# Feature-major rewrite of a hybrid decoder block: gates and state-space output inside the attention steps

### What does this kernel compute?

```python
mod = silu(c) @ w_ada + b_ada            # 2048 x 12288
sh1, sc1, g1, sh2, sc2, g2 = split(mod, 6)
h = rmsnorm(x, norm1_g) * (1 + sc1) + sh1
q, k, v, u, gate_a, gate_s = split(h @ w_in + b_in)     # widths 1024, 256, 256, 512, 2048, 2048
attn = sliding_window_attention(q, k, v, sinks, bias)   # 16 heads of 64, 4 key/value heads, window 128
y = s5_ssm(u, ...)                       # x_t = A x_{t-1} + B u_t, y = Re(C x) + D u; 32 groups x 64 complex states
z = gelu(y); z = z * sigmoid(z @ w_glu + b_glu)
merged = sigmoid(gate_a) * (attn @ w_attn_proj) + sigmoid(gate_s) * (z @ w_ssm_proj)
x = x + g1 * (merged @ w_out)
h2 = rmsnorm(x, norm2_g) * (1 + sc2) + sh2
x = x + g2 * (square(relu(h2 @ w_ff1)) @ w_ff2)         # 2048 -> 8192 -> 2048
return rmsnorm(x, final_g)
```

### Which lines change?

A new program for the same result. All activations keep features on partitions and tokens along the free axis, from the load of `x` (laid out so by the host, tokens of a 128-block in a fixed permutation, eight interleaved groups of 16) to the output. What it does, by part:

- The sum of squares of a norm is taken over partitions by a float32 matmul with ones (`sums`), and the reciprocal root is spread back over partitions by a matmul with a diagonal (`spread`). There are no transposes of activations and no `rowb`.
- `w_out` and `w_ff2` are used as the stationary operand like all other weights; per-channel factors are then per-partition scalars, and the residual add is one operation.
- Modulation: the vector is the stationary operand (32 equal columns), weights stream 512 wide, 8 matmuls per 1024 KB tile; 16 tiles before the first pass, 32 tiles within it.
- The prefix is 8 units of 256 tokens, only `u`, with the norm's factor applied after the projection; its recurrence is a tree, and that of a main pass is a hardware scan on rotated values.
- The attention steps of a main pass hold also the 64 groups of gate projections (16 matmuls each) and the state-space output and GLU. Sigmoids are taken as tanh.
- All weights pass through one ring of 5 slots, 1024 KB each, laid out by the host so that a partition's part is contiguous.
- The keys are projected once (2 column tiles, not 8) and copied into a tile whose halves are zero. The position bias is, as before, added to the scores by a matmul with the identity; it now covers both heads of a step at 512 columns.

```diff
 IN_SPECS = {
-    "x": [TOK, D], "xp": [TOK, D], ...
-    "w_ada": [D, 6 * D], ... "w_in": [D, 6144], ... "w_ff1": [D, 4 * D], "w_ff2": [4 * D, D],
+    "x": [8, 128, 16, 256], "xp": [8, 128, 16, 256], "xl": [128, 16, 128], "cst": [128, NCST], "par": [128, NPAR],
+    "bg": [128, 17, 256], "w_ada": [6, 8, 128, 4096], "w_q": [4, 128, 4096], "w_k": [128, 4096], "w_v": [128, 4096],
+    "w_u": [2, 128, 4096], "w_ga": [8, 128, 4096], "w_gs": [8, 128, 4096], "w_glu": [128, 2048], "w_m": [8, 128, 3072],
+    "w_o": [8, 128, 4096], "w_1": [32, 128, 4096], "w_2": [4, 8, 128, 4096],
 }
...
+    ring = [buf("ring%d" % i, RING + 8192 * i, [128, 16, 256], BF16) for i in range(NSLOT)]   # NSLOT = 5
...
+        def sums(tag, src, n, key=None):
...
+            for i in range(n):
+                for k in range(parts):
+                    lo = (k * n + i) * 128
+                    mm = t.matmul(pb[6][:, i:i + 1], lhsT=src[:, lo:lo + 128], rhs=ones_f[:, 0:1], start=k == 0, stop=k == parts - 1)
...
+        def spread(tag, src, n, by):
...
+            t.matmul(pb[7][:, 0:n * 128], lhsT=ones_f[:], rhs=src[:, 0:n, :].rearrange("p a b -> p (a b)"), start=True, stop=True)...
...
+        def ada(sec, n, b):
...
+            for kk in range(2):
+                for i4 in range(4):
+                    mm = t.matmul(pb[b][32 * i4:32 * i4 + 32, :], lhsT=cs32[:, 2 * n + kk, :], rhs=ring_a[i][:, kk, i4 * 512:(i4 + 1) * 512], ...)
...
+            for s_ in range(66):
+                if s_ < 64:
+                    nb, hp_ = s_ // 8, s_ % 8
...
+                    b = 2 + s_ % 2
+                    fill(b, (a_p, (p, s_)))
+                    t.matmul(pb[b][:], lhsT=q[p][:, hp_, nb * 128:(nb + 1) * 128], rhs=kz[:, hp_ // 4, :, nb * 128:nb * 128 + 256],
+                             start=True, stop=False)
+                    mm = t.matmul(pb[b][:], lhsT=identb[:], rhs=biasm[:, hp_, :, :].rearrange("p a b -> p (a b)"), start=False, stop=not first)
...
+                if s_ in UNIT_C:      # 8 of the steps: state-space output, 8 or 4 FIR matmuls and 32 of 32 output columns
...
+                if s_ in GLU:         # 8 of the steps: 4 matmuls of the GLU
...
+                if s_ < 64:
+                    T, mc, hf = s_ // 4, (s_ % 4) // 2, s_ % 2
+                    i = tile(("g", p, T))
+                    fill(s_ % 2, (d_g, (p, s_)))
+                    for kc in range(16):
+                        mm = t.matmul(pb[s_ % 2][:], lhsT=ring[i][:, kc, mc * 128:(mc + 1) * 128], rhs=h[p][:, kc, hf * 512:(hf + 1) * 512],
+                                      start=kc == 0, stop=kc == 15)
+                    mm.then_inc(mm_g.sem, mm_g.up((p, s_)))
+                if 1 <= s_ < 65:
+                    sj = s_ - 1
+                    t.wait_ge(a_p.sem, a_p.at((p, sj)))
+                    t.wait_ge(d_pd.sem, d_pd.at((p, sj)))
+                    fill(4, (a_pt, (p, sj)))
...                                   # 4 matmuls pr x dgt, 128 wide
+                if s_ >= 2:
...
+                    t.wait_ge(a_pt.sem, a_pt.at((p, sj)))
...                                   # 2 matmuls vT x pT, 256 wide
+                if p == 0:
...
+                    if s_ in ADA_Y:   # 20 of the steps: one modulation tile
+                        ada(*ADA_Y[s_], 7)
...
-                        for q_, (n, wt, k0, src) in enumerate(((8, s3, 0, qb), (16, s1, 0, h), (4, s3, 8, zf), (16, s2, 0, h))):
...                                   # merge: 8 + 4 matmuls remain of 44
+                    for kc in range(8):
+                        mm = t.matmul(pb[b][:], lhsT=ring_m[i][:, kc, ms], rhs=q[p][:, kc, cols], start=kc == 0, stop=kc == 7)
...
+                    for kc in range(4):
+                        mm = t.matmul(pb[b + 1][:], lhsT=ring_m[i][:, 8 + kc, ms], rhs=zf[p][:, kc, cols], start=kc == 0, stop=kc == 3)
...
     # ScalarE, one attention step
+                    for e2 in range(2):
...
+                        ins = a.activation(out=pr[i][:, e2, :], in_=pb[2 + i][:, e2 * 256:(e2 + 1) * 256], func=AF.Exp,
+                                           bias=st[i][:, e2:e2 + 1], scale=1.0, accum_out=st[i][:, 2 + e2:3 + e2])
...
+                    a.activation(out=pT[i][:].rearrange("p a b c -> p (a b c)"), in_=pb[4][:], func=AF.Copy)...
...
+                    a.activation(out=pb[s_ % 2][:], in_=pb[s_ % 2][:], func=AF.Tanh, bias=(hga if T < 8 else hgs)[:, m:m + 1], scale=0.5)...
...
     # VectorE, one attention step
+                    kept(v.reduce_max(out=st[i][:, 6:8], in_=pb[2 + i][:].rearrange("p (e n) -> p e n", e=2), axis=mybir.AxisListType.X))
...
+                    ts((mg if T < 8 else gs)[p][:, m, hf * 512:(hf + 1) * 512], pb[s_ % 2][:], 0.5, M, 0.5, A)...
...
     # VectorE, scan of a main pass
+            for pair in range(16):
+                rb = rho[:, pair:pair + 1].to_broadcast([128, 128])
+                kept(v.tensor_tensor_scan(out=Zr[:, pair, :], data0=rb, data1=U1[:, pair, :], initial=ini[:, 0, pair:pair + 1], op0=M, op1=A))
+                kept(v.tensor_tensor_scan(out=U2[:, pair, :], data0=rb, data1=Zi[:, pair, :], initial=ini[:, 1, pair:pair + 1], op0=M, op1=A))
...
     # VectorE, after w_ff2
-                        tt(tw[:], pb[4 + it2 % 4][:], rowb[:, cols], M).then_inc(d_tw.sem, d_tw.up((ps, gq, cb, t8)))
-                        v.wait_ge(d_tw.sem, d_tw.at((ps, gq, cb, t8)))
-                        tt(acc[:, t8, cols], acc[:, t8, cols], tw[:], A).then_inc(d_f2.sem, d_f2.up((ps, gq, cb, t8)))
+                    xv = x1[p][hf][:, :, m, :]
+                    stt(xv, pb[MB["f2", p, gq, ig]][:].rearrange("p (k n) -> p k n", k=2), mo(5)[:, m:m + 1], xv, M, A)...
```

More of the change, by code:

```diff
@@ new lines @@
+MB = mlp_banks()
+ADA_Y = {}
+for _T in range(16):
+    for _s in ([4 * _T + 1, 4 * _T + 3] if _T % 4 == 3 else [4 * _T + 1]):
+        _a = len(ADA_Y)
+        ADA_Y[_s] = ((2, 4, 3)[_a // 8], _a % 8)
+ADA_LAST = {s: v[0] for s, v in ADA_Y.items() if v[1] == 7}
+UNIT_C = {3 + 2 * n: (n // 2, 1 - n % 2) for n in range(8)}
+GLU = {20 + n: (n // 2, n % 2) for n in range(8)}
+ADA_M = {1: 4, 3: 5, 5: 6, 7: 7}
+ADA_WO = {3: 0, 9: 1, 13: 2, 18: 3, 26: 4}
+ADA_F1 = {4: 5, 22: 6, 26: 7}
+XROUND = 6
+LATE = (range(0, 3), range(3, 6), range(6, 9), range(9, 12), range(12, 16))
@@ L47, in up @@
         self.counts[key] = self.n
+        self.all["steps"] += 1
+        self.all["step_of"][self.name, key] = self.all["steps"]
         return by
     def at(self, key):
[L51 to L70, removed]
+        return self.counts[key] if self.all["known"] else self.counts.get(key, 1)
 def emit(counts):
@@ L96, in emit @@
[L96 to L105, removed]
@@ new lines, in emit, with c_, p_, p3 @@
+    uni = lin("uni", [128, 2, 16], F32)
+    eps_t = lin("eps", [128, 1], F32)
+    rt = [lin("rt%d" % i, [128, 4], F32) for i in range(2)]
+    rinvx = lin("rinvx", [128, 8], F32)
+    def c_(name):
+        lo, hi = CST_AT[name]
+        return cst[:, lo:hi]
+    def p_(name):
+        lo, hi = PAR_AT[name]
+        return par[:, lo:hi]
+    def p3(name):
+        return p_(name).rearrange("p (g q) -> p g q", q=16)
+    identf = c_("identf")
+    sel = c_("sel")
+    def mo(sec):
+        return mod[:, 16 * sec:16 * sec + 16]
@@ new lines, in ada @@
+        def ada(sec, n, b):
+            i = tile(("ada", sec, n))
+            if n == 0:
+                fill(b, (d_mod, sec))
+            for kk in range(2):
+                for i4 in range(4):
+                    mm = t.matmul(pb[b][32 * i4:32 * i4 + 32, :], lhsT=cs32[:, 2 * n + kk, :], rhs=ring_a[i][:, kk, i4 * 512:(i4 + 1) * 512],
+                                  start=n == 0 and kk == 0, stop=n == 7 and kk == 1, skip_group_check=True)
+            mm.then_inc(mm_ada.sem, mm_ada.up((sec, n)))
@@ new lines, in ada_cols @@
+        def ada_cols(sec, b):
+            i = slot_of["ada", sec, 7]
+            t.wait_ge(a_row.sem, a_row.at(sec))
+            for s_ in range(4):
+                mm = t.matmul(pb[b][:, s_ * 4:(s_ + 1) * 4], lhsT=rowsb[i][:, s_ * 128:(s_ + 1) * 128], rhs=sel, start=True, stop=True)
+            mm.then_inc(mm_col.sem, mm_col.up(sec))
+        def sums(tag, src, n, key=None):
+            t.wait_ge(d_add.sem, d_add.at((tag, 16 // (4 // n) - 1) if key is None else key))
+            fill(6, (a_rt, tag))
+            parts = 4 // n
+            for i in range(n):
+                for k in range(parts):
+                    lo = (k * n + i) * 128
+                    mm = t.matmul(pb[6][:, i:i + 1], lhsT=src[:, lo:lo + 128], rhs=ones_f[:, 0:1], start=k == 0, stop=k == parts - 1)
+            mm.then_inc(mm_sum.sem, mm_sum.up(tag))
@@ new lines, in k_group, with v_group @@
+        def k_group(p, a, hf):
+            i = tile(("k", p))
+            cols = slice(hf * 512, (hf + 1) * 512)
+            proj(("k", p, a, hf), ((a_k, (p, a, hf)), (d_k, (p, a, hf))), 512, lambda kc: ring[i][:, kc, a * 128:(a + 1) * 128],
+                 lambda kc: h[p][:, kc, cols], lambda o: o[:])
```

(188 more changed lines are left out.)

2518 lines of the change are left out of this document (1288 added, 1230 removed).

### Where does the old version spend its time?

One profiled execution on the slowest core, in us unless ns is written; L12 is line 12 of the kernel. 1 busy time (PEld: TensorE's weight loads), 2 busy tenths in 40 slices (PEclk: granted clock), 3 DMA queues, 4 the chain that ended last, 5 costly groups with the idle time before them and its releaser, 6 DMA issues.

```text
span 5274.6 us, 57773 instructions; the slowest of 8 cores (5223.5 to 5274.6 us)
## 1 busy us (share of the span) xinstructions
PE 3613.1 (69%) x20021; PEld 1781.3 (34%) x20320; DVE 1933.1 (37%) x4776; ACT 954.5 (18%) x2105; POOL 409.9 (8%) x375
## 2 busy tenths in 40 slices
PE   0134277541259975999999487540399759999997
PEld 0022233331224432444444243320244324444443
DVE  3723311667322233223232302678422332322324
ACT  0044131530011104000101232520011031001011
POOL 0010121110010000000000031100000000000000
PEclk9986688555579987999999787555699879999998
DMA  9232555049365261445445554000463523444543
GB/s 151 61 114 68 79 79 50 1 71 154 71 82 72 40 126 29 68 80 80 73 71 80 146 65 45 1 17 24 52 80 44 118 43 64 80 67 78 80 76 108
DMA packets 454394, 381.53 MB, mean 72 GB/s; under 512 B 138976, under 2 KB 443104, under 8 KB 443744
## 3 DMA queue, kind: packets, MB, share of 16 engines
q0 software_dynamic: 438416, 281.56, 39.0%
q1 hardware_dynamic: 15696, 96.25, 5.3%
HBM read 636.26 MB, written 23.07 MB: 125 GB/s over the span
## 4 chain that ended last, share of the span: by engine, by line
PE 59%; DVE 14%; DMA 13%; issue 7%; ACT 6%; POOL 1%; DVEq 0%; ACTq 0%; SPq 0%; POOLq 0%
PE pb L802 17%; PE pb L813 17%; PE pb L760 12%; DMA wsl<-w_ada 6%; PE pb L784 4%; PE pb L590 4%; DVE yt L1034 2%; ACT junk L837 2%; DVE stat L1305 1%; DMA wsl<-w_out 1%; ACT ptile L921 1%; PE pb L603 1%; PE pb L613 1%; DMA ws<-w_sp 1%; ACT xh L844 1%
## 5 line engine op out<-in xcount | busy, mean ns | idle before, releaser
L813 PE MATMUL pb<-wsl,hid 128*128 128x512 bf16 x4016 | 881.1, 379 | 19.5 <-DVE hid L1026 15.3
L802 PE MATMUL pb<-mg,wsl 128*128 128x512 bf16 x4012 | 884.2, 380 | 5.2 <-issue 0.9
L813 PEld LDWEIGHTS pb<-wsl,hid 128*128 128x128 bf16 x4096 | 400.2, 98 | 500.4 <-issue 19.0
L802 PEld LDWEIGHTS pb<-mg,wsl 128*128 128x128 bf16 x4096 | 401.6, 98 | 486.4 <-issue 5.8
L1026 DVE TENSOR_TENSOR tmpw<-pb,rowb 128x512 f32<-128x512 f32 x320 | 221.4, 692 | 680.2 <-PE pb L813 519.9
L760 PE MATMUL pb<-h,ws 128*128 128x512 bf16 x2008 | 462.1, 380 | 2.1
L1026 DVE TENSOR_TENSOR hid<-rl 128x512 bf16<-128x512 f32 x256 | 177.3, 692 | 714.6 <-ACT rl L1007 714.6
L1007 ACT ACTIVATE rl<-pb 128x512 f32<-128x512 f32 x256 | 152.8, 597 | 1411.2 <-PE pb L802 1411.2
L579 PE MATMUL pb<-identb,xh 128*128 128x128 bf16 x768 | 76.9, 281 | 474.8 <-ACT xh L844 473.3
L760 PEld LDWEIGHTS pb<-h,ws 128*128 128x128 bf16 x2048 | 201.0, 98 | 243.7 <-issue 3.7
L548 PE MATMUL pb<-cs,wsl 128*128 128x1 bf16 x1536 | 44.2, 165 | 289.9 <-DMA wsl<-w_ada 260.5
(11 more groups left out here) (246 smaller groups left out, 4000.3 us busy)
## 6 DMA issues: line engine op xcount, KB each, us to landing
wsl<-w_ff POOLq DMA_DIRECT2D x64, 2048.0 KB, 14.7
wsl<-w_ada POOLq DMA_DIRECT2D x24, 2048.0 KB, 25.5
ws<-w_in POOLq DMA_DIRECT2D x32, 1024.0 KB, 13.8
wsl<-w_in POOLq DMA_DIRECT2D x8, 2048.0 KB, 28.6
xst<-xp SPq DMA_DIRECT2D x16, 1024.0 KB, 6.0
wsl<-w_in POOLq DMA_DIRECT2D x64, 256.0 KB, 9.6
xst<-x SPq DMA_DIRECT2D x16, 1024.0 KB, 8.7
acc<-x SPq DMA_DIRECT2D x16, 1024.0 KB, 18.0
```

Source lines behind the costliest of these rows:

```text
L802: mm = t.matmul(pb[b][:], lhsT=slotD[i][:, kc, mc * 128:(mc + 1) * 128], rhs=mg[:, kc, half * 512:(half + 1) * 512], start=kc == 0, stop=k ...
L813: mm = t.matmul(pb[b][:], lhsT=hid[:, kc, t8 * 128:(t8 + 1) * 128], rhs=slotD[i][:, kc, :], start=kc == 0, stop=kc == 15)
```

### How fast was the old version?

| what | value |
|---|---|
| time, median of 3 (range) | 5290.97 us (5287.74 to 5328.56) |
| the profiled execution's own span | 5274.6 us, slowest of 8 cores (5223.5 to 5274.6) |
| TensorE matmul busy | 3613.1 us (69%), 20021 instructions |
| VectorE busy | 1933.1 us (37%), 4776 instructions |
| ScalarE busy | 954.5 us (18%) |
| GpSimd busy | 409.9 us (8%) |
| DMA moved | 381.53 MB, 72 GB/s on average |
| chain that ended last | PE 59%, DVE 14%, DMA 13%, issue 7%, ACT 6% |

### What happened to the run time?

New time over old: 0.6916, so faster.

The new program takes 3663.43 us (median of 4; fastest 3662.62) against 5309.77 us (fastest 5287.74): a ratio of 0.6916, 95% interval 0.6887 to 0.6944, or about 1627 us less (5290.97 less 3663.43). In some executions of most kernels here the cores of one die show a lower granted clock and take longer; times are compared without these, and as the profiled execution here is one of them, its trace is read on core 0, which spans 3664.8 us.

A forecast was written before the change was run, and what follows sets the result against it. TensorE was to set the pace: two passes 3070 us, work outside them 375, scan bubbles 80, other modulation tiles 56, tail 35, sum 3616; with 75 for small waits 3690 us, range 3480 to 3960.

The forecast's parts named there:

- Large matmuls cost 0.220 us each when dense, 6528 per pass: TensorE in a main pass: 6528 large matmuls at 0.220 us when dense, 1437 us per pass.
- Gates fill the waits of the attention steps and keep the clock near 1 in them: Attention steps: 1024 gate matmuls per pass move into the 64 steps; dense gates keep the granted clock near 1.
- TensorE sets the step, at 4.4 us: Attention step: 20 matmuls, 4.4 us, outlast ScalarE's four operations of 0.6 us and VectorE's work, so TensorE should set it.
- Scan bubbles of 80 us: Outside the matmul work of the passes: 80 us in all allowed for bubbles at the scan.
- Modulation at the start, norms, prefix units and tree: 375 us: Outside the passes: modulation weights to 165 us, norms about 60, eight prefix units at about 13 each, tree 50; 375 us.
- 32 modulation tiles within the passes, 56 us: Modulation tiles not done at the start: 32 tiles at 8 matmuls each, 56 us.
- 75 us for small waits: Allowance over the whole kernel: 75 us for small waits, added to the sum of 3616 us.
- Against it: one weight ring whose loads follow one another: Weight loads: 258 tiles through five slots, 13.8 us each one behind another, 3560 us, hidden only if loads overlap.
- the slow case: Attention steps starve with extra modulation loads, 21 us a tile, nothing overlapped: about 5400 us; chance of slower 0.02.

### Why the time fell by 31%, and where the prediction was right and wrong

The time forecast was 3690 us, with a range of 3480 to 3960; it came to 3663 us, against 5291 before.

**The main cause, shown.** No single part makes the 31%. The largest that was isolated is the place of the gate projections: in the changed kernel each attention step also holds 16 of their matmuls. With the 64 gate groups of a pass behind the attention steps, all else kept, the kernel took 4125 us: 462 of the 1627 us saved, 28%. The steps take as long with the gates (346 us) as without (344 us), since TensorE waits in them for the softmax chain: with nothing else in the steps, at 4.86 us each, it waited 188 of 311 us for one ScalarE copy. Three more parts were measured alone: the scan's short form 160 us, the modulation tiles within the steps 101 us, the place of the state-space output 82 us. With all four undone the kernel took 4398 us, so together they give 735 us, 45% of the gain (one by one they add up to 805).

The 462 us are measured against a bare loop that the rewrite itself had made slower, 4.86 us a step and not the old 3.6. Against the kernel before, attention and merge with the gates took 586 us of the last pass (240 and 346) and now take 430 (346 and 84), the state-space output included: 156 us a pass, not 231.

**The rest, seen in the traces but not isolated.** Some 890 us lie elsewhere, of which the stages account for about 840. Of these the start up to the first attention step gave 278 us (prefix in units, no transposes, no padded key projection), the start of the last pass 156, the two stretches between `w_out` and feed-forward 155 (they held row building, transposes and a norm; now that norm runs within the matmuls of `w_out`). The others are twice their figure in the last pass: the new form of the state-space output about 170, the state input and scan 140 (168 us against 98 with the old scan; the masked copies are gone and there are seven rounds, not eight), the merges about 78 (346 us against 223 for the gates plus 84). The bare steps gave 140 us back: 310 us a pass and not 240. Which change within a stage gave its share was not tested.

Point by point:

- *Large matmuls cost 0.220 us each when dense, 6528 per pass.* Right: the feed-forward of 4096 took 894 to 900 us (0.218 to 0.220), the merge of 384 took 84 to 86, `w_out` 113 to 116. The Trainium skill, "TensorE: Matmul & The Clock Gate", section "Back-to-back issue gap", gives columns over 2.4 GHz plus 2.5 ns for an isolated gap, 216 ns at 512 columns, and about 131 ns for a sustained stream of pairs of weight load and matmul. Each of these matmuls had its own weight load, and the trace shows 218 ns: it agrees with the first figure within 2%, and not with the second.
- *Gates fill the waits of the attention steps and keep the clock near 1 in them.* Right: 0.99, against 0.50 in bare steps. These are the levels 2.4 and 1.2 GHz. The gates paid twice: they filled the waits, and the attention's own matmuls ran at the higher level, 1.15 us a step and not 1.86. The Trainium skill, "TensorE: Matmul & The Clock Gate", section "Loop structure matters more than you think", says that matmuls kept back to back stay at the fast clock; the trace agrees.
- *TensorE sets the step, at 4.4 us.* Right in the main, but too short, and for a reason that does not carry. With gates and nothing else a step took 309/64 = 4.83 us; TensorE was busy 288 of the 309 us and waited 19 for the ScalarE copy. With state-space output and GLU, put at 40 us and measured at 37, the steps took 346 us in the last pass for a predicted 321. The prediction set TensorE's work against the busy times of ScalarE and VectorE, one engine at a time. The bare steps show what that misses: at most 2.0 us of work on any engine, but 4.86 us a step, since each engine's order ties the others into one chain. That the chain was about as long as TensorE's work with gates, so that it added little, was luck.
- *Scan bubbles of 80 us.* Too large: TensorE waited 9.5 and 9.9 us. The query projections cover more than was assumed.
- *Modulation at the start, norms, prefix units and tree: 375 us.* Too small; but for the modulation its terms were put without a row. With the pass's own projections and half of the bubbles the forecast put the first step at about 528 us; it came at 618. The modulation end was met (168 us for 165). Norms and waits up to the first prefix unit took about 111 us, not 60 (167 us to 335, less about 56 for the projections of keys, values and `u`); in 35 us of them TensorE waited while VectorE built rotation tables, a load of the prefix tokens took 15 us, and their norm was summed. From there to the first attention step it took about 226 us, not 154 (282 us, less 56 for the query projections): eight units of about 15 us, not 13; the tree 66 us, not 50, as TensorE waited 41 us for the first one, which stands ahead of the next unit's norm, and 25 us for the second; and 38 us, of them 16 for the prefix's state input, that had no term. Against that, the 40 us of bubble did not come.
- *32 modulation tiles within the passes, 56 us.* Too large: a tile's eight matmuls took 0.55 us together and not eight times 0.220, so 32 tiles are about 18 us. The prediction took matmuls of 32 output columns for full ones.
- *75 us for small waits.* It paid for other errors, and that 3690 lies within 27 us of the result is in part luck. The start came 90 us late and the last pass's steps took 25 us more; against that, the last pass's projections with their bubble took 21 us less, the two feed-forward stages with their modulation about 29 less, the first pass's steps with theirs 8 less, and no more small waits were left for the 75 us.
- *Against it: one weight ring whose loads follow one another.* Did not happen. The loads overlapped: a 1024 KB tile of the feed-forward landed in 8.9 us (median; a 2048 KB one in 14.7 before), a gate tile in 9.6 to 10.2 (tiles of the same matrix in 13.8 before), and TensorE waited for weights only ahead of the first pass, 91 us, for the modulation. The 21 us a tile of the slow case came from no row; of the weight loads of this size only the four of `w_u` had so long a median (21.2 us, core 0), and TensorE did not wait for them.

### What carries over to other kernels?

Where a chain of small operations over several engines sets the pace of a loop, look for dense independent TensorE work of the same phase and put it into the loop in pieces of about the length of the chain's wait: here 3.5 us of gates a step against a wait of 3.0 us made 223 us per pass all but free, and the granted clock of the loop rose from 0.50 to 0.99. Other sizes of piece were not tried. To say what such a loop costs, walk once round it in program order for each engine, and do not compare sums of busy time: a copy behind three exponentials and one PSUM bank made a step of 4.86 us out of 2 us of work on each engine. Removing operations of an engine that is not waited for (the second VectorE operation of the feed-forward) gave nothing here, but shortening work that is waited for (the scan) gave nearly all of what it saved, 80 us a pass, until the query projections covered the rest.

### What did the hardware show that was not expected?

- Small matmuls that use 32 rows or 32 columns of the array overlapped: 64 of 32 rows and 128 columns took 1.07 us at full clock (17 ns each), the 32 of 32 output columns in a state-space output unit 0.63 us, and the eight of a modulation tile (32 output columns, 512 wide) 0.55 us, where eight full ones take 1.74 us at 218 ns.
- VectorE's hardware scan over 128 columns took 0.458 us, against 0.33 us for one multiply-add of the same width; with the rotation around them, 32 scans took 42 us of VectorE a pass where 448 multiply-adds took 128 us.
- All eight cores ran dense matmuls at once at a granted clock of 1.00: with the gates behind the steps, every core showed 1.00 over the same 800 us of feed-forward (3250 to 4050 us), and was busy for at least 796 of them.
